# Bias tables and the keys' norm in a slot that joins the weight ring late, and eight output units moved ahead of three key units

### What is the reference?

```python
y = jnp.concatenate([rmsnorm(oa, gain_a), rmsnorm(ob, gain_b), rmsnorm(oc, gain_c)], axis=-1)
h = h + y @ w_out
mem_n = rmsnorm(mem, norm_mem[l])
h = h + memory_cross_attn(rmsnorm(h, norm_xattn[l]), mem_n, wq_x[l], wk_x[l], wv_x[l], wo_x[l])
h = h + swiglu(rmsnorm(h, norm_ffn[l]), w_gate[l], w_up[l], w_down[l])
...
return rmsnorm(h, norm_final)
```

### What does the change do?

- `PLAN`: out 0 to 7 stand directly behind k 12, then k 13, out 8 to 11, k 14, k 15 and the values C1. Before, k 12 and k 13 were followed by out 0 to 3, k 14, out 4 to 7, k 15, out 8 to 11.
- A 25th slot, `LATE` = 24. Until k 15 it holds the bias tables of attentions 0 to 14 (two buffers), `k_odd` and `rstd_key`, which had tensors of their own; then it joins the ring. SP waits for `k_done` of k 15 before it first fills it. The bias table of attention 15 goes to `mixed_use`, the tensor that now holds `chunk` and `rstd_tok`.
- The norm of A and B is ready earlier: its root stands inside `attend`, ahead of the copy of pT, and `invert`, `gained`, `scaled` stand ahead of the lo split of k 13.
- The memory's keys `km` go to `own`, the transposed gate `gT` to the first half of `tokens`.
- The last norm's gain is no longer copied as 128 rows (512 KB). Eight rows of 256 columns and four 8 x 128 choice matrices are copied (24 KB), behind the last `xo` unit; at down (4, 1) four matmuls spread them over the partitions into PSUM, and ScalarE copies the result to `own`.

```diff
-    plan += [("k", FIRST_C1), ("k", FIRST_C1 + 1)] + [("out", i) for i in range(4)]
-    plan += [("k", FIRST_C1 + 2)] + [("out", i) for i in range(4, 8)] + [("k", FIRST_C1 + 3)]
-    plan += [("out", i) for i in range(8, 12)] + [("v", V_C1, i) for i in range(4)]
+    plan += [("k", FIRST_C1)] + [("out", i) for i in range(8)] + [("k", FIRST_C1 + 1)] + [("out", i) for i in range(8, 12)]
+    plan += [("k", FIRST_C1 + 2), ("k", FIRST_C1 + 3)] + [("v", V_C1, i) for i in range(4)]
...
-SLOTS = 24
+SLOTS = 25
...
+LATE = X_RAW + 4
+SLOT_FREE += [AT["k", LAST] + 1]
...
+        chunk, rstd_tok = mixed_use[:, :HALF], mixed_use[:, HALF:]
+        bias, bias_last = kept(LATE, 0, 2, SEQ), mixed_use[:, :mixer_keys(LAST)]
+        k_odd, rstd_key = (slot_raw[LATE][:, at * SEQ:(at + 1) * SEQ] for at in (2, 3))
...
+                if slot == LATE and used == SLOT_FREE[slot]:
+
+                    sp.wait_ge(k_done, k_index(LAST) + 1)
...
+                if n == HOST[AT["k", FIRST_C1]]:
+                    root(N_AB, rstd_tok[:, :], ps[:, 5, :2 * OWN], D_MODEL // 4)
                 act.wait_ge(turned, n + 1)
...
-                    act.dma_start(tokens[:, :KT * OWN], final_gain).then_inc(gain_y_landed, 16)
                 if step == ("xo", X_HEADS - 1):
                     square_h(1)
+                    act.dma_start(gain_rows, final_gain).then_inc(gain_y_landed, 16)
+                    for c in range(4):
+                        act.dma_start(spread_by[c], choice[:, tile_of(c)]).then_inc(gain_y_landed, 16)
...
+                if step == ("k", FIRST_C1):
+                    invert(N_AB, rstd_tok[:, :])
+                    settle(gained(0, 8))
+                    scaled(0, 4, rstd_tok[:, :OWN])
+                    scaled(4, 4, rstd_tok[:, OWN:]).then_inc(scaled_done, 1)
...
+                if step == ("down", FC - 2, 1) and t == 3:
+                    pe.wait_ge(gain_y_landed, 5 * 16)
+                    pe.wait_ge(g_done, FC - 1)
+                    for c in range(4):
+                        last = mm(ps[:, c // 2, c % 2 * HALF:(c % 2 + 1) * HALF], spread_by[c], gain_rows, start=True, stop=True)
+                    last.then_inc(gain_y_spread, 1)
```

More of the change, by code:

```diff
@@ L140 @@
 SLOT_FREE += [AT["k", FIRST_C] + 2, MV_DONE[3]] + [hi_free(s) for s in range(HI)]
-X_RAW = SLOTS - 4
+X_RAW = 20
 SLOT_FREE += [0] * (X_RAW - RING0) + [AT["v", V_B, 0] + 1] * 4
+LATE = X_RAW + 4
+SLOT_FREE += [AT["k", LAST] + 1]
 X_PIECES = [0, 1, 2, 4, 6, 8, 10, 12, 14]
@@ L217, in x_tiles, with build @@
     return 4 * split_at(u) if split_at(u) < 4 else None
-def build(nc, x_own, x_keys, x_last, rows, mem, stream, gains, final_gain, sinks, bias_table, identity, pairs, out):
+def build(nc, x_own, x_keys, x_last, rows, mem, stream, gains, final_gain, choice, sinks, bias_table, identity, pairs,
+          out):
     with ExitStack() as ctx:
@@ L239, in build @@
         pT = sb("pT", [P, WIDE])
-        bias = sb("bias", [P, 2, SEQ])
-        k_odd = sb("k_odd", [P, SEQ])
         q_diag = sb("q_diag", [P, 2, P])
-        chunk = sb("chunk", [P, HALF])
-        rstd_key = sb("rstd_key", [P, SEQ])
-        rstd_tok = sb("rstd_tok", [P, 2 * OWN])
+        mixed_use = sb("mixed_use", [P, HALF + 2 * OWN])
         v_a = sb("v_a", [P, MB, P])
@@ L304, in build @@
         rstd_mem_row = v_a[:, :, :].rearrange("p a n -> p (a n)")
-        km = bias[:, :, :].rearrange("p a (h n) -> p (a h) n", n=MEM_LEN)
+        km = own[:, :, :].rearrange("p k n -> p (k n)").rearrange("p (h n) -> p h n", n=MEM_LEN)
         xqT = q_diag[:, :, :].rearrange("p a (h n) -> p (a h) n", n=OWN)
@@ L308, in build @@
         silu, g_tok = probs, pT
-        gT = [bias[:, s, :] for s in range(2)]
-        gain_y = tiles(tokens[:, :KT * OWN], WIDE)
+        gT = [tokens[:, s * WIDE:(s + 1) * WIDE] for s in range(2)]
+        gain_rows = chunk[:2 * 4, :]
+        spread_by = [at[:2 * 4, c % 2 * P:(c % 2 + 1) * P] for c in range(4)
+                     for at in ((q_diag[:, :, :].rearrange("p a n -> p (a n)"), rstd_mem_row)[c // 2],)]
+        gain_y = own[:, :, :].rearrange("p k n -> p (k n)").rearrange("p (b n) -> p b n", n=WIDE)
         y = h
@@ L339, in value_bank, with bias_of @@
             return ps[:, 7, tile_of(b)] if group == V_A else ps[:, V_BANKS[group][b], :]
+        def bias_of(n):
+            return bias_last[:, :] if n == LAST else bias[:, n % 2, :mixer_keys(n)]
         def pT_of(n):
@@ L355, in build @@
         gain_landed, tables_landed, own_landed = sem("gain_landed"), sem("tables_landed"), sem("own_landed")
-        gain_y_landed = sem("gain_y_landed")
+        gain_y_landed, gain_y_spread, gain_y_kept = sem("gain_y_landed"), sem("gain_y_spread"), sem("gain_y_kept")
         rows_landed = [sem(f"rows_landed{b}") for b in range(MB)]
@@ L421, in _ @@
                     sp.wait_ge(w_used, used)
-                if slot >= X_RAW and used == SLOT_FREE[slot]:
+                if X_RAW <= slot < LATE and used == SLOT_FREE[slot]:
                     sp.wait_ge(x_summed, 1)
+                if slot == LATE and used == SLOT_FREE[slot]:
+                    sp.wait_ge(k_done, k_index(LAST) + 1)
                 if u in QUARTERED:
@@ L537, in load_bias @@
                 w = mixer_keys(n)
-                act.dma_start(bias[:, n % 2, :w], bias_table[:, BIAS_AT[n]:BIAS_AT[n] + w])\
+                if n == LAST:
+                    act.wait_ge(spread_done, 1)
+                    act.wait_ge(scaled_done, 1)
+                act.dma_start(bias_of(n), bias_table[:, BIAS_AT[n]:BIAS_AT[n] + w])\
                     .then_inc(bias_landed[n % 2], 16)
@@ L631, in _ @@
                 if step == ("k", FIRST_C1):
-                    root(N_AB, rstd_tok[:, :], ps[:, 5, :2 * OWN], D_MODEL // 4)
                     act.wait_ge(rows_summed, MB)
@@ L685, in _ @@
                     nc.scalar.activation(gT[j % 2][:, :w], ps[:, 6 + j % 2, :w], ACT.Copy).then_inc(gT_done, 1)
+                if step == ("down", FC - 2, 1):
+                    act.wait_ge(gain_y_spread, 1)
+                    for b in range(2):
+                        nc.scalar.activation(gain_y[:, b, :], ps[:, b, :], ACT.Copy).then_inc(gain_y_kept, 1)
             nc.scalar.activation(spare, eps, ACT.Sqrt)
@@ L765, in softmax @@
                 first = sink[:, n:n + 1] if with_sink else LOWEST
-                settle(nc.vector.tensor_tensor_reduce(probs[:, :w], ps[:, 6, :w], bias[:, s, :w], 1.0, first, ALU.add,
+                settle(nc.vector.tensor_tensor_reduce(probs[:, :w], ps[:, 6, :w], bias_of(n), 1.0, first, ALU.add,
                                                       ALU.max, row_max[s][:, 0:1]))
@@ L904, in _ @@
                 if step == ("k", FIRST_C1):
[L905 to L908, removed]
                     dve.wait_ge(out_copied, FIRST_C1)
@@ L963, in _ @@
                                                    ALU.mult, ALU.mult).then_inc(g_done, 1)
-            dve.wait_ge(gain_y_landed, 16)
+            dve.wait_ge(gain_y_kept, 2)
             dve.wait_ge(h_kept, 1)
@@ L1396 @@
                                  col(norm_ffn)], axis=1),
-        "final_gain": by_half(np.repeat(np.asarray(norm_final).reshape(1, D_MODEL), OWN, axis=0)),
+        "final_gain": by_half(np.asarray(norm_final).reshape(1, D_MODEL)).reshape(8, HALF),
+        "choice": np.concatenate([np.repeat(np.eye(8, dtype=np.float32)[:, [c, 4 + c]], OWN, axis=1) for c in range(4)], axis=1),
         "sinks": np.repeat(sink_rows, OWN, axis=0),
@@ L1417 @@
           t["x_last"].rearrange("i p (k n) -> i p k n", n=REST), t["rows"], t["mem"], t["stream"], t["gains"],
-          t["final_gain"], t["sinks"], t["bias_table"], t["identity"], t["pairs"], out)
+          t["final_gain"], t["choice"], t["sinks"], t["bias_table"], t["identity"], t["pairs"], out)
     results = run_bass_kernel_spmd(nc, in_maps, core_ids=list(range(CORES))).results
```

1 line of the change is left out of this document (removed).

### What does the profiler show before the change?

One profiled execution on the slowest core, in us unless ns is written; L12 is line 12 of the kernel. 1 busy time (PEld: TensorE's weight loads), 2 busy tenths in 40 slices (PEclk: granted clock), 3 DMA queues, 4 the chain that ended last, 5 costly groups with the idle time before them and its releaser, 6 DMA issues.

```text
span 760.5 us, 8162 instructions; the slowest of 8 cores (756.3 to 760.5 us)
## 1 busy us (share of the span) xinstructions
PE 651.7 (86%) x3462; PEld 388.4 (51%) x3462; DVE 177.1 (23%) x298; ACT 155.9 (21%) x246; POOL 21.5 (3%) x50
## 2 busy tenths in 40 slices
PE   8999999999999999999989999666666666576666
PEld 7797877778988667868843333111111111112311
DVE  4675333332436222455510000000000000000001
ACT  4761432222224211444422000000000000000001
POOL 0120200000000000000000000000000000000000
PEclk9999999999999999999999999999999999999999
DMA  8999988329566999999999999999999999999995
GB/s 211 302 336 324 340 303 274 131 66 293 181 195 227 297 326 311 323 326 338 333 345 343 344 333 333 339 344 347 337 340 337 349 344 335 333 347 342 345 338 176
DMA packets 38053, 229.84 MB, mean 302 GB/s; under 512 B 4480, under 2 KB 6528, under 8 KB 12288
## 3 DMA queue, kind: packets, MB, share of 16 engines
q1 hardware_dynamic: 34992, 222.18, 87.4%
q10 hardware_dynamic: 3024, 7.12, 3.2%
HBM read 228.76 MB, written 0.52 MB: 301 GB/s over the span
## 4 chain that ended last, share of the span: by engine, by line
PE 59%; DMA 38%; SPq 1%; ACT 1%; DVE 0%; issue 0%; ACTq 0%
DMA slot_raw<-stream 38%; PE ps L978 12%; PE ps L980 11%; PE ps L979 11%; PE ps L1126 8%; PE ps L1107 7%; PE ps L1113 5%; PE ps L997 1%; PE ps L984 1%; PE ps L1017 1%; SPq L431 1%; SPq L397 0%; SPq L433 0%; PE ps L1050 0%; PE ps L1248 0%
## 5 line engine op out<-in xcount | busy, mean ns | idle before, releaser
L1126 PE MATMUL ps<-slot_raw,own 128*64 128x512 f32 x640 | 150.8, 608 | 52.3 <-DMA slot_raw<-stream 52.0
L978 PE MATMUL ps<-slot 128*128 128x512 f32 (+2 forms) x480 | 179.2, 373 | 1.4 <-DVE slot L717 1.4
L980 PE MATMUL ps<-slot 128*128 128x512 f32 (+2 forms) x480 | 170.2, 355 | 0.0
L979 PE MATMUL ps<-slot 128*128 128x512 f32 (+2 forms) x480 | 170.0, 354 | 0.0
L1126 PEld LDWEIGHTS ps<-slot_raw,own 128*64 128x64 f32 x640 | 42.2, 138 | 158.9 <-DMA slot_raw<-stream 84.6
L1107 PE MATMUL ps<-slot_raw,bias 128*64 128x512 f32 x352 | 85.2, 608 | 37.4 <-DMA slot_raw<-stream 37.3
L978 PEld LDWEIGHTS ps<-slot 128*128 128x128 f32 x480 | 90.5, 189 | 19.8 <-issue 6.1
L979 PEld LDWEIGHTS ps<-slot 128*128 128x128 f32 x480 | 90.6, 189 | 11.3 <-issue 1.0
L980 PEld LDWEIGHTS ps<-slot 128*128 128x128 f32 x480 | 90.5, 188 | 10.5
L962 DVE SCALAR_TENSOR_TENSOR pT<-ps,small,probs 128x512 f32<-128x512 f32 (+1 forms) x6 | 4.2, 706 | 312.9 <-PE ps L1126 264.2
L1107 PEld LDWEIGHTS ps<-slot_raw,bias 128*64 128x64 f32 x352 | 23.0, 137 | 95.0 <-DMA slot_raw<-stream 56.3
(11 more groups left out here) (136 smaller groups left out, 295.2 us busy)
## 6 DMA issues: line engine op xcount, KB each, us to landing
slot_raw<-stream SPq DMA_DIRECT2D x199, 1024.0 KB, 29.4
slot_raw<-stream SPq DMA_DIRECT2D x16, 256.0 KB, 13.4
slot_raw<-stream SPq DMA_DIRECT2D x6, 512.0 KB, 17.0
slot_raw<-x_keys SPq DMA_DIRECT2D x7, 384.0 KB, 13.4
slot_raw<-rows ACTq DMA_DIRECT2D x2, 1024.0 KB, 11.0
bias<-bias_table ACTq DMA_DIRECT2D x8, 192.0 KB, 4.5
slot_raw<-x_last SPq DMA_DIRECT2D x4, 256.0 KB, 15.3
bias<-bias_table ACTq DMA_DIRECT2D x4, 256.0 KB, 4.9
```

Source lines behind the costliest of these rows:

```text
L978: mm(dst, l_hi, r_hi, start=start, stop=False)
L979: mm(dst, l_hi, r_lo, start=False, stop=False)
L980: return mm(dst, l_lo, r_hi, start=False, stop=stop)
L1126: return mm(ps[half_of(t % 2), bank, :], own[:, k, :], ring(v)[:, quarter(t)], start=k == 0, stop=k == KT - 1)
```

### How fast was the old version?

| copy | before | after |
|---|---|---|
| 47 | k 12 | k 12 |
| 48 | k 13 | out 0 |
| 49 to 52 | out 0 to 3 | out 1 to 4 |
| 53 | k 14 | out 5 |
| 54, 55 | out 4, 5 | out 6, 7 |
| 56, 57 | out 6, 7 | k 13, out 8 |
| 58 | k 15 | out 9 |
| 59, 60 | out 8, 9 | out 10, 11 |
| 61, 62 | out 10, 11 | k 14, k 15 |
| 63 | values C1 0 | k 15, and its keys scaled |
| 64 | values C1 0 | values C1 0 |
| 65 | values C1 1 | values C1 0 |
| memory, two copies of 512 KB | behind copy 64 | behind copy 65 |

### What was expected?

TensorE was taken to bound the kernel until about 475 us, then the copies; time counts through when the DMA engines become permanently busy. 4.9 + 1.5 = 6.4 us off 763.2 gave 756.8, range 754.3 to 760.1.

### Faster or slower?

Faster: a run takes 0.85% less time than it did.

The changed kernel takes 756.7 us (median of 4 runs, 755.36 to 757.12), the kernel before took 763.2 beside it on the same chip (median of 3). The ratio is 0.9915 [0.990, 0.993], which is 6.5 us of 763.2. The forecast was 756.8.

What follows compares the result with a forecast made beforehand.

Steps and rivals of the forecast that it cites:

- the bytes: Final gain's copy of 512 KB dropped from the stretch where the DMA engines are always busy: 1.5 us saved.
- The order closes the hole of 240 to 248: Out 0 to 7 ahead of k 13 release copies 48 to 55 sooner, ending DMA idle time: 1.8 us.
- The slot is one copy, 3.1: The 25th slot lets copy 63 go after k 15, at 287.3 instead of 296.2 us: 3.1 us gained.
- Copy 64 as the place of the comparison: Copy 64, issued at 296.2 us into an empty queue, lands at 301.2 to 302.2 instead of 306.6: 4.9 us gained.
- The work is the same: Reordered TensorE units take equal time, so k 15 ends at 286.7 us and values C1 0 again at 296.2.
- I see no new hole: Behind 300 us no later copy finds the queue dry; those issued between 312 and 329 keep at least 4.1 us.
- Out 0 without a wait: Scaled rows are ready at 234.6 to 235.2 us for out 0 at 236.2: slack 1.0 to 1.6 us.
- The slower rival: TensorE waits for splits at k 15, values C1 0 and C1 1, up to 12.6 us: 769.4 us, chance 0.06.
- low pace: Copies slow after a restart behind 297 us, or out 0 waits 3 us; 3.1 us lost: 759.9, chance 0.15.
- the neighbours' idle time: Other cores already used the idle memory time, so only the 1.5 us of bytes are saved: 761.7, chance 0.07.
- The faster one: Nearly all DMA idle time of 240 to 300 us is regained, 8.2 us with the bytes: 755.0, chance 0.11.
- The first wait for a copy in the gates some 6 us earlier.: Sign expected in the profile after: TensorE's first wait for a copy in the gates comes some 6 us earlier.

Runs made afterwards that it cites:

- the two runs of the changed kernel elsewhere: The changed kernel with no edit, run twice on another chip: ratios 0.9899 and 0.9913 to the kernel before, which took 770.9 to 771.2 us there.
- the first run alone: The changed kernel with no edit, first of its two repeats on the other chip: ratio 0.9899 [0.9884, 0.9914] to the kernel before.

### Why was the prediction right, and where it was not?

- **The sum.** 6.4 us forecast, 6.5 by the ratio. Its parts: order and slot 5.9 by the landing of copy 64 (forecast 4.9), the bytes 1.6 by the landings between copies 76 and 95 (forecast 1.5); the spans of the two profiled executions fell by 7.1, the ratio says 6.5, and the two runs of the changed kernel elsewhere 7.8 and 6.7. The mechanism was right; that the total was met within 0.1 us is in part luck, since its largest term was 1.0 us too small.
- **The order closes the hole of 240 to 248.** Shown: 1.00 and 0.99 for 0.37 and 0.14, and the hole comes back with the old order alone.
- **The slot is one copy, 3.1.** Shown: 2.9 us lost without it (3.4 against the first run alone), and 3.3 us in the landing of copy 64. That it is worth little in the old order is shown too (0.4). The order alone gives 3.0 where I had 1.8; 1.0 of the difference is the shorter work of TensorE of the next point, the rest lies in the spread of the runs.
- **Copy 64 as the place of the comparison.** The term was 4.9 us and is 5.9 in the mean of the cores, in two parts. The time from issue to landing fell from 9.9 to 5.8 us, which is 4.1; I had 5.0 to 6.0 from the rows, and single cores show 4.8 to 7.1 (core 4, on which I had reckoned, 7.1). The issue itself came 1.8 us earlier (295.3, then 293.5), where I had 0.3 (296.5, then 296.2). Of the 1.8, 0.4 us lie ahead of k 12 already (copy 47 issued at 234.5, then 234.1). Another 0.4 is the place in SP's queue: before, copies 63 and 64 had the same release and 64 went out behind 63 (294.9, then 295.3); these are my 0.3. The last 1.0 is a TensorE that needs 59.4 us from the end of k 12 to that of values C1 0 for 60.4 before. "The work is the same" was the step that missed: the eight outs take 13.73 us for 14.04, k 13 takes 10.0 for 10.4, k 15 9.3 for 9.5 and values C1 0 9.3 for 9.4. It is the order and not the execution: before the change it is 60.4 on each core, and in the reruns of the changed kernel, on both chips, 59.3 on each. Why those matmuls are a little closer together in the new order I did not settle.
- **By the page's fit.** DMA: Bandwidth & Descriptors of the Trainium skill (Anatomy of one DMA) gave 4.4 us for the copy and a gain of 6.0. The gain measured is near it, the copy isn't: 4.8 us is the least of the eight cores. The rows decide; the gain came to 5.9 by the earlier release.
- **"The queue runs dry at 296.1 just before copy 64 is issued."** It ran dry, but at 293.8 and, first, ahead of copy 62, which waits for k 15: two holes of about 2 us on core 3. They cost little against the sum, since the pace was as reckoned: 14 copies from 47 to 61 took 287.5 - 241.2 = 46.3 us, 3.31 each with the bias loads among them.
- **"I see no new hole" behind 300.** Wrong. Copy 66 waits for values C1 1 at 302, and the share of 300 to 304 is 0.92 on core 3 (0.83 where the kernel was run again). What I overlooked: the earlier trace rows start at 312, and nothing in them speaks of copy 66, which was issued at 303.5, behind the memory's two copies. It costs 0.2 us at the most between the gains at copies 64 and 76 (5.9, then 5.7).
- **Out 0 without a wait.** Shown, slack 1.4 us (forecast 1.0 to 1.6). The rule beside it, that each microsecond of wait costs one, is right for TensorE that works (3.44 in, 3.4 out) and wrong for one that stands still: 3.8 us cost 6.6. Had the norm not been moved, the change would have gained 1.2 us in place of 7.8.
- **No wait between splits.** Shown: TensorE has no wait in 225 to 310 on any core. The slower rival falls (769.4 us), and so do low pace (759.9) and the neighbours' idle time (761.7), by the 756.7 measured. The faster one (8.2 us gained) is nearer than its number suggests: the landings add up to 5.9 + 1.6 = 7.5 us, and one rerun has 7.8 [6.6, 8.9]. Its mechanism, no idle time left in 240 to 300, is not what happened: two holes are left there.
- **"The first wait for a copy in the gates some 6 us earlier."** Wrong in sign. What TensorE waited for, us, times, longest: before, in 476 to 480 us (core 4), and after, in 480 to 484 (core 3), with no wait for a copy ahead of either:

```profile
PE ps L1126 <- DMA slot_raw<-stream: 2.4, 2, 1.3
```

```profile
PE ps L1149 <- DMA slot_raw<-stream: 2.0, 2, 1.3
```

 Copies that land earlier give TensorE a larger stock; it reaches the end of the stock later, in the mean of the cores at unit 119 in place of 115, 5 us on. A gain ahead of a saturated stream moved the first wait back, not forward.

### What carries over to other kernels?

Where the end is bound by a stream of copies, look for the last time at which its queue was dry, and compare both kernels at the first copy that is issued there: all that closes earlier holes was worth here only what that copy still kept. More room (a slot) paid here only once an earlier release (the order) had emptied the queue ahead of it, and what closes one hole may open the next. A wait of TensorE that a reorder would bring must be costed with the clock it may lose (3.8 us of waiting cost 6.6 here), or be filled with work.

### What did the runs show of the hardware?

- A gap of 3.8 us on TensorE was followed by a granted clock of 0.50 (1.2 GHz) on seven of eight cores, and the 13.95 us of matmuls behind it took up to 16.91: 3.0 us for the clock, beside the gap itself. With work in the gap it stayed at 1.00 on all eight. TensorE: Matmul & The Clock Gate of the Trainium skill (Part 1: The HAM clock gate) has half rate as the default state and activity as what releases it; the trace agrees.
- A copy of 1 MB that found its queue empty landed 4.8 to 7.1 us after its issue by core, mean 5.8, with others issued right behind it; before the change those issued singly took 5.0 to 5.4.
- At the same DMA share (0.98 and 0.99 in 252 to 284) the cores moved 316 GB/s in one order of the units and 336 in the other: the share alone does not tell the pace.
- The same megabytes in quarters of 256 KB filled the holes of 284 to 296 and moved the end by 0.1 us in one comparison and 1.1 in the other (the same kernel run twice differs by as much).
